# A streaming encoder step on one core: which activation tables are loaded, and where the loads are asked for

## The chip, the cores and the metric

One core of one Trainium2 chip runs the whole program in one launch. The metric is the device time of one execution in microseconds (us), the median of several runs; smaller is better. Engines: PE (TensorE) multiplies matrices into PSUM, DVE (VectorE) and POOL (GpSimd) do elementwise work, ACT (ScalarE) computes functions such as Exp, Ln, Sigmoid, Tanh and Silu and also copies and squares, SP (SyncE) issues DMA transfers. ScalarE evaluates its functions from a table set; an instruction that the profile calls ACT_TABLE_LOAD puts another set in place. Copy, Square and Identity run under every set that this trace shows in use.

## The reference, cut to what matters

1088 tokens (a prompt of 1024 and a chunk of 64) go through two layers of width 1024, in fp32. Each layer is

```
h = rmsnorm(x, g);  p = h @ w_in
x = x + concat(mixer_1(p), mixer_2(p)) @ w_out
x = x + swiglu(rmsnorm(x, g2))
```

and a last rmsnorm closes the step. Layer 0 mixes with windowed attention (A) and RWKV-7 (B), layer 1 with chunk-band attention (C) and a convolution module (D). The parts that use ScalarE's tables:

```
rmsnorm:  xf * rsqrt(mean(xf * xf) + 1e-6)
B:        decay = exp(-exp(-softplus(-(w0 + tanh(wd) @ w2)) - 0.5));  a = sigmoid(a0 + ad @ a2);  g = sigmoid(gd) @ g2
          kk = kk / max(sqrt(sum(kk * kk)), 1e-12);  y = (y - mean) * rsqrt(var + 64e-5) * ...
A, C:     softmax
D:        u = pd[:, :512] * sigmoid(pd[:, 512:]);  zn = (z - mean) * rsqrt(var + 1e-5) * ...;  silu(zn)
swiglu:   silu(h @ wg) * (h @ wu) @ wd
```

## The kernel before, in words

Activations lie feature-major: 128 features on the partitions, 1088 tokens along the free dimension, in three token groups of 384, 384 and 320. The program is written out by hand, one instruction stream for each engine, ordered by semaphores. Five places matter; the stretches are those of the profile.

**Weight stages** (`pe_stage`, `act_stage`, `pool_stage`). A weight tile is loaded by SP, split by ScalarE (`w_hi`, L425) and POOL (`w_lo`, L459), and multiplied in three passes by TensorE (L331 to L333). Two tiles are in work in two sets of PSUM banks, so TensorE can go one tile ahead of DVE's evacuation.

**Norms** (`act_rstd`, L564 to L572). Sums of squares go through TensorE (L386) and DVE (L561); ScalarE then makes the reciprocal root of three token groups as Ln, Ln, Ln, Exp, Exp, Exp with a scale of -0.5. Norm 0 opens layer 0, norms 1 and 3 stand ahead of the feed-forward parts, norm 2 opens layer 1, norm 4 closes the step. In the stages of norms 0 to 3, DVE needs the result for the evacuation of the first tile; after norm 4 there are only 24 multiplications on DVE (L2057) and the stores.

**Sigmoid and Tanh ahead of RWKV** (`act_squash`, L831 and L832), in the last step of the first weight stage.

**RWKV** (L835 to L1431), four pairs of heads, each as three waves in four phases. `over_pairs` calls `pre(0)`, `main(0, None)`, and then for each pair m the four phases and `main(m + 1, m)`; the last call is `main(None, 3)`. ScalarE's part of `pre` is Sigmoid (`decay_gate`, L861), Square (L849), Sigmoid (`rate_gate`, L870), Copy (L853), Identity (`key_rate`, L878), Ln (`norm_log`, L884). For the pairs after the first the same steps lie in the last phase of the pair before (L935 to L948, here called the boundary), between a copy of `h_all` (L940) and of y (`store_y`, L922). `main` is Exp (L898), Exp (L900), Exp (L901), Square of the mean-free y (L905), Exp (L907), and for the pair that ends Ln (L910) and Exp (L913). TensorE's small products with 363 columns (L982, `spread`) feed these: gates, norms, mean, variance, bonus. DVE's long run of `main` (L1273 to L1300) takes their results; its L1283 waits for the third Exp of the pair (`exp_ready`, L907).

**Attention C** (`att_act`, L1567 to L1622, and `ln_root`, L1773). 36 steps, in each of them Exp and copies on ScalarE (L1578, L1597, L1606). At step 31 `ln_root` adds Ln and Exp over 1088 tokens for module D; at the end four Silu follow (L1782). Ahead of the steps a dummy Exp (L1618) brings its table in.

What sets the loads: the program's builder follows which set is loaded and puts a load ahead of an operation whose function that set lacks; a set can also be asked for by name. Unasked, Ln came from one set and Exp from another.

Of the kernel before, what the change touches and what calls it, by code (L numbers as in the profile page):

```python
# [65 lines left out]
LN_EPS = 1e-5  # L66
DECAY = float(np.exp(-0.5))
TAPS = 31
N_CONST = 19 * 16
UW = 2 * (TAPS - 1) + NT  # L70
ZW = UW - (TAPS - 1)
# [47 lines left out]
def trunk(nc, d):  # L119

    ctx = ExitStack()
    with ctx:
# [440 lines left out]

        def act_rstd(act, norm):  # L564

            for g, (c0, cn) in enumerate(GROUPS):
                act.wait_ge(sm["stat_read"], norm * NG + g + 1)
                act.activation(rstd[:, c0:c0 + cn], rstd[:, c0:c0 + cn], ACT.Ln).then_inc(sm["ms_ready"], 1)
            for g, (c0, cn) in enumerate(GROUPS):
                act.wait_ge(sm["ms_ready"], norm * NG + g + 1)  # L570
                act.activation(rstd[:, c0:c0 + cn], rstd[:, c0:c0 + cn], ACT.Exp, scale=-0.5)\
                   .then_inc(sm["rstd_ready"], 1)  # L572
# [262 lines left out]
        def rwkv_act(act):  # L835

            def key_squares(p):

                if p:
                    act.wait_ge(sm["bonus_done"], p)  # L840
                    act.wait_ge(sm["ab_done"], 9 * p)
                    act.wait_ge(sm["hat_ready"], 3 * p)
                key_square(p)
                key_scaled(p)

            def key_square(p):
                if p:
                    act.wait_ge(sm["yb_done"], 3 * p - 1)
                act.activation(kk_[:, 0:W1], key_tile(p), ACT.Square, scale=rw_par[:, p, 2:3])\  # L849
                   .then_inc(sm["ksq_ready"], 1)  # L850

            def key_scaled(p):
                act.activation(bt_[:, 0:W1], key_tile(p), ACT.Copy, scale=rw_par[:, p, 2:3])\  # L853
                   .then_inc(sm["kks_ready"], 1)

            def decay_gate(p):

                if p:
                    act.wait_ge(sm["tm_done"], 9 * p)
                act.wait_ge(sm["low_done"], 2 * p + 1)  # L860
                act.activation(thirds(at_rt[:, 0, 0:W1]), PS[:, 0:3, 0:G3], ACT.Sigmoid, bias=rw_par[:, p, 0:1])\  # L861
                   .then_inc(sm["sg_ready"], 1)

            def rate_gate(p):

                if p:
                    act.wait_ge(sm["yb_done"], 3 * p - 1)
                act.wait_ge(sm["low_done"], 2 * p + 2)
                bank = 0 if p else 3
                act.activation(thirds(bonus[:, 0:W1]), PS[:, bank:bank + 3, 0:G3], ACT.Sigmoid, bias=rw_par[:, p, 1:2])\  # L870
                   .then_inc(sm["sg_ready"], 1)

            def key_rate(p):

                act.wait_ge(sm["sg_ready"], 2 * p + 2)
                if p == 0:
                    act.wait_ge(sm["gated"], 1)
                act.activation(kh[:, 0:W1], bonus[:, 0:W1], ACT.Identity, scale=rw_par[:, p, 3:4],  # L878
                               bias=rw_par[:, p, 7:8]).then_inc(sm["affine_ready"], 1)

            def norm_log(p):

                act.wait_ge(sm["ss_done"], p + 1)
                act.activation(thirds(kk_[:, 0:W1]), PS[:, 0:3, 0:G3], ACT.Ln, bias=rw_eps[:, 0:1])\  # L884
                   .then_inc(sm["log_ready"], 1)

            def pre(p):
                decay_gate(p)
                key_square(p)
                rate_gate(p)  # L890
                key_scaled(p)
                key_rate(p)
                norm_log(p)

            def main(p, f):
                if p is not None:
                    act.wait_ge(sm["log_ready"], 2 * p if p else 1)
                    act.activation(kk_[:, 0:W1], kk_[:, 0:W1], ACT.Exp, scale=-0.5).then_inc(sm["root_ready"], 1)  # L898
                    act.wait_ge(sm["cum_ready"], p + 1)
                    act.activation(pinv[:, 0:W1], kt_[:, 0:W1], ACT.Exp, scale=DECAY).then_inc(sm["exp_ready"], 1)  # L900
                    act.activation(at_rt[:, 0, 0:W1], at_rt[:, 0, 0:W1], ACT.Exp, scale=-DECAY)\  # L901
                       .then_inc(sm["exp_ready"], 1)
                if f is not None:
                    act.wait_ge(sm["mean_done"], f + 1)
                    act.activation(thirds(y_var), PS[:, 3:6, 0:G3], ACT.Square).then_inc(sm["yc_ready"], 1)  # L905
                if p is not None:
                    act.activation(at_rt[:, 1, 0:W1], kt_[:, 0:W1], ACT.Exp, scale=-DECAY).then_inc(sm["exp_ready"], 1)  # L907
                if f is not None:
                    act.wait_ge(sm["var_done"], f + 1)
                    act.activation(thirds(y_var), PS[:, 0:3, 0:G3], ACT.Ln, scale=1.0 / HD, bias=rw_eps[:, 1:2])\  # L910
                       .then_inc(sm["log_ready"], 1)
                    act.wait_ge(sm["log_ready"], 2 * f + 3 if p is not None else 2 * PAIRS)
                    act.activation(y_var[:, :], y_var[:, :], ACT.Exp, scale=-0.5).then_inc(sm["vroot_ready"], 1)  # L913

            def phase(m, back, front):
                qb = None if back is None else 3 * m + back
                qf = None if front is None else 3 * m + front

                def store_y():
                    act.wait_ge(sm["yb_done"], qb + 1)  # L920
                    for blk, n, c0 in wave_runs(back):
                        ins = act.activation(  # L922
                            at_rt[:, 1, c0:c0 + n * P].rearrange("p (b a c) -> p b a c", a=2, c=CHUNK),
                            PS[:, 6:8, blk * CHUNK:(blk + n) * CHUNK].rearrange("p a (b c) -> p b a c", c=CHUNK),
                            ACT.Copy)
                    ins.then_inc(sm["y_stored"], 1)

                if front == 1:
                    act.wait_ge(sm["rw_loaded"], 16)
                if front is not None:  # L930
                    for blk in range(WAVE):
                        act.wait_ge(sm["tm_done"], 3 * qf + (blk + 1))
                        act.activation(tm[front % 2][blk][:, :, :], PS[:, TM_BANKS[blk], :].rearrange("p (a b) -> p a b", a=4),
                                       ACT.Copy).then_inc(sm["tm_ready"], 1)
                if front is None and m + 1 < PAIRS:  # L935
                    key_squares(m + 1)
                    decay_gate(m + 1)
                if back is not None:
                    act.wait_ge(sm["mh_done"], qb + 1)
                    act.activation(h_all[:, :, :].rearrange("p (b a) c -> p b a c", a=2),  # L940
                                   PS[:, 4:6, WAVE * HD:2 * WAVE * HD].rearrange("p a (b c) -> p b a c", c=HD),
                                   ACT.Copy).then_inc(sm["hbd_ready"], 1)
                if front is None:
                    if m + 1 < PAIRS:
                        rate_gate(m + 1)
                        norm_log(m + 1)
                        key_rate(m + 1)
                    store_y()  # L948
                    return
                act.wait_ge(sm["akv_done"], qf + 1)  # L950
                act.activation(akv[front % 2][:, :, :, :].rearrange("p h b c -> p (h b c)"), PS[:, 1, 0:6 * HD],
                               ACT.Copy).then_inc(sm["akv_ready"], 1)
                for l in range(LEVELS - 1):
                    for h in range(2):
                        act.wait_ge(sm["y_done"], 10 * qf + (2 * l + h + 1))
                        act.activation(y_sb[:, h, :, :].rearrange("p b c -> p (b c)"),
                                       PS[:, 2 * h, 0:WAVE * CHUNK], ACT.Copy).then_inc(sm["ysb_ready"], 1)
                    if l == 3 and back is not None:
                        store_y()

            over_pairs(pre, main, phase)
# [605 lines left out]
        def att_act(act, cfg):  # L1567
# [47 lines left out]
                    ln_silu(act, range(1, 4))  # L1615

            if cfg["norm"]:
                act.activation(ln_r[:, 0:1], ident[:, 0:1], ACT.Exp)  # L1618
                each_step((scale, OUT_LAG), (evac, TURN_LAG), (exps, 0), (lambda n: norm(n) if n == ROOT_STEP else None, 0),
                          (lambda n: norm(n) if n != ROOT_STEP else None, TURN_LAG))  # L1620
            else:
# [568 lines left out]
```

## Time and profile before

| | us |
|---|---|
| median of 3 runs | 2994.2 |
| lowest, highest | 2987.2, 2996.8 |
| profiled execution, its own time | 2993.34 |
| its span, first to last instruction | 2991.6 |
| ScalarE busy in the span | 776.6 (26%) |
| TensorE busy in the span | 2795.5 (93%) |
| mean granted TensorE clock | 0.976 |

The span is what the trace covers; the execution's own time has 1.7 us around it. Busy time of TensorE is modelled from pipelined records. A row of the timeline gives start, duration, engine, line, output and inputs, and in brackets how long the engine sat idle before it and what released it. The granted clock is a share of 2.4 GHz.

### The profile page before, as it was taken

Reading aid. Unit: us, or ns where it says so; the run is one execution under the profiler, and the core shown is the slowest. Engines: PE = TensorE matmul, PEld = TensorE weight load, DVE = VectorE, ACT = ScalarE, POOL = GpSimd, SP = SyncE. Lnnn points to the kernel's source line nnn. Section 1 sums busy time; section 2 is a strip of 40 time slices with the busy share of each in tenths; the row PEclk is TensorE's granted clock in tenths of the full one; section 3 lists DMA queues with packets and bytes.
Section 4 is the critical chain, followed back from the end, with each engine's and each line's share of the span. In section 5 each row is a group of like instructions: output and inputs, shape, how many; then the busy total and the mean of one; then the engine's idle time right before and its main releaser. Section 6 shows DMA issues by size and latency. Waiting matters only on the chain.

```text
span 2991.6 us, 58330 instructions
## 1 busy us (share of the span) xinstructions
PE 2795.5 (93%) x24001; PEld 2647.4 (88%) x24001; DVE 1168.6 (39%) x2252; ACT 776.6 (26%) x1468; POOL 830.4 (28%) x628
## 2 busy tenths in 40 slices
PE   7997877788899999999999999887999999999997
PEld 6996765575899999999999999766999999999996
DVE  5137676654332221112123599964142121221223
ACT  4003334426332121121122310356041221211211
POOL 2121000001343232232236422221632332332345
PEclk9998999998999999999999999998999999999998
DMA  6594000000211111111111211202111111111112
GB/s 153 59 62 44 4 3 2 3 7 17 96 35 39 53 42 44 48 42 43 50 40 44 105 47 51 88 1 75 43 43 41 51 37 48 43 42 49 43 41 76
DMA packets 54147, 138.67 MB, mean 46 GB/s; under 512 B 7392, under 2 KB 23392, under 8 KB 53728
## 3 DMA queue, kind: packets, MB, share of 16 engines
q1 hardware_dynamic: 53984, 136.31, 18.0%
q8 instruction: 124, 2.03, 0.3%
q14 instruction: 39, 0.32, 0.0%
HBM read 119.71 MB, written 16.59 MB: 46 GB/s over the span
## 4 chain that ended last, share of the span: by engine, by line
PE 79%; issue 8%; DVE 6%; ACT 4%; POOL 1%; SPq 1%; DMA 1%; POOLq 0%; ACTq 0%; DVEq 0%
PE PS L331 22%; PE PS L333 22%; PE PS L332 22%; PE PS L1492 2%; PE PS L1089 1%; PE PS L982 1%; DVE h_lo L503 1%; PE PS L1559 1%; POOL w_lo L459 1%; PE PS L1533 1%; SPq L1829 1%; PE PS L1101 1%; PE PS L1039 1%; DVE xx L1420 1%; PE PS L1104 1%
## 5 line engine op out<-in xcount | busy, mean ns | idle before, releaser
L331 PE MATMUL PS<-h_hi,w_hi 128*128 128x384 f32 (+1 forms) x3456 | 1134.5, 328 | 37.5 <-DVE h_lo L503 26.1
L332 PE MATMUL PS<-h_lo,w_hi 128*128 128x384 f32 (+1 forms) x3456 | 1132.3, 328 | 0.0
L333 PE MATMUL PS<-h_hi,w_lo 128*128 128x384 f32 (+1 forms) x3456 | 1132.2, 328 | 0.0
L459 POOL TENSOR_TENSOR w_lo<-w_raw,w_hi 128x1024 fp32r<-128x1024 f32 (+2 forms) x208 | 474.2, 2280 | 1087.4 <-ACT w_hi L425 1087.4
L331 PEld LDWEIGHTS PS<-h_hi,w_hi 128*128 128x128 f32 x3456 | 652.4, 189 | 39.9 <-issue 38.1
L332 PEld LDWEIGHTS PS<-h_lo,w_hi 128*128 128x128 f32 x3456 | 652.3, 189 | 0.3
L333 PEld LDWEIGHTS PS<-h_hi,w_lo 128*128 128x128 f32 x3456 | 652.3, 189 | 0.0
L425 ACT ACTIVATE w_hi<-w_raw 128x1024 fp32r<-128x1024 f32 (+2 forms) x208 | 202.0, 971 | 889.3 <-PE PS L333 852.8
L333 PE MATMUL PS<-hid_hi,w_lo 128*128 128x384 f32 (+1 forms) x1056 | 346.9, 329 | 0.0
L331 PE MATMUL PS<-hid_hi,w_hi 128*128 128x384 f32 (+1 forms) x1056 | 346.7, 328 | 0.0
L332 PE MATMUL PS<-hid_lo,w_hi 128*128 128x384 f32 (+1 forms) x1056 | 346.6, 328 | 0.0
L750 DVE TENSOR_TENSOR x<-PS,x 128x384 f32 (+2 forms) x240 | 128.4, 536 | 543.7 <-PE PS L333 538.1
L578 DVE TENSOR_TENSOR gate_t<-PS,rstd 128x384 f32<-128x384 f32 x144 | 76.2, 535 | 413.6 <-PE PS L333 407.3
L578 DVE TENSOR_TENSOR up_t<-PS,rstd 128x384 f32<-128x384 f32 x144 | 77.1, 535 | 379.8 <-PE PS L333 379.8
L738 POOL TENSOR_TENSOR hid_lo<-hid_t,hid_hi 128x384 f32 (+1 forms) x132 | 128.6, 975 | 317.3 <-ACT hid_hi L728 317.3
L332 PEld LDWEIGHTS PS<-hid_lo,w_hi 128*128 128x128 f32 x1056 | 198.3, 188 | 0.0
L333 PEld LDWEIGHTS PS<-hid_hi,w_lo 128*128 128x128 f32 x1056 | 198.3, 188 | 0.0
L331 PEld LDWEIGHTS PS<-hid_hi,w_hi 128*128 128x128 f32 x1056 | 198.3, 188 | 0.0
L1739 DVE SCALAR_TENSOR_TENSOR zc<-u_buf,conv_par,zc 128x1118 f32<-128x1118 f32 x116 | 192.6, 1660 | 3.1
L728 ACT ACTIVATE hid_hi<-hid_t 128x384 f32 (+1 forms) x132 | 67.1, 508 | 436.7 <-DVE hid_t L714 436.7
L694 ACT ACTIVATE gate_t<-gate_t 128x384 f32<-128x384 f32 x132 | 66.6, 508 | 365.9 <-DVE gate_t L578 365.9
L972 POOL TENSOR_TENSOR m_diag<-eye,decay_end 128x384 f32<-128x384 f32 x12 | 12.6, 1051 | 362.5 <-DVE xx L1387 195.4
(261 smaller groups left out, 2711.0 us busy)
## 6 DMA issues: line engine op xcount, KB each, us to landing
w_raw<-in_w_gu SPq DMA_DIRECT2D x88, 512.0 KB, 3.5
w_raw<-in_w_d SPq DMA_DIRECT2D x48, 384.0 KB, 3.1
w_raw<-in_w_e SPq DMA_DIRECT2D x20, 512.0 KB, 6.2
w_raw<-in_w_o SPq DMA_DIRECT2D x20, 512.0 KB, 3.4
x<-in_x SPq DMA_DIRECT2D x4, 1536.0 KB, 9.4
x_home<-x SPq DMA_DIRECT2D x1, 4352.0 KB, 13.3
w_raw<-in_w_oe SPq DMA_DIRECT2D x8, 512.0 KB, 6.3
w_raw<-in_w_d SPq DMA_DIRECT2D x16, 256.0 KB, 2.7
```

Source lines behind the costliest of these rows:

```text
L331: pe.matmul(out, w_h, a_h, start=k == 0, stop=False)
L332: pe.matmul(out, w_h, a_l, start=False, stop=False)
L333: last = pe.matmul(out, w_l, a_h, start=False, stop=k == kn - 1)
L425: act.activation(w_hi[slot][:, 0:kn, :], w_raw[slot][:, 0:kn, :], ACT.Copy).then_inc(sm["w_hi_ready"], 1)
L459: pool.tensor_tensor(w_lo[slot][:, 0:kn, :], w_raw[slot][:, 0:kn, :], w_hi[slot][:, 0:kn, :].bitcast(F32), ALU.subtract).then_inc(sm["w_lo ...
L578: ins = dve.tensor_tensor(out, PS[:, NG * slot + g, 0:cn], rstd[:, c0:c0 + cn], ALU.mult)
L694: act.activation(gate_t[:, g, 0:cn], gate_t[:, g, 0:cn], func).then_inc(sm["gate_ready"], 1)
L728: act.activation(hid_hi[:, ds(j, 1), c0:c0 + cn], hid_t[:, g % 2, 0:cn], ACT.Copy)\
L738: pool.tensor_tensor(hid_lo[:, ds(j, 1), c0:c0 + cn], hid_t[:, g % 2, 0:cn], hid_hi[:, ds(j, 1), c0:c0 + cn].bitcast(F32), ALU.subtract).t ...
L750: dve.tensor_tensor(x[:, ds(i, 1), c0:c0 + cn], PS[:, NG * slot + g, 0:cn], x[:, ds(i, 1), c0:c0 + cn], ALU.add).then_inc(sm["evac_done"], 1)
L1492: last = pe.matmul(PS[0:rows, col // 512, col % 512:col % 512 + cn], cfg["q"](m)[halves[h], b * P:b * P + rows], src(h, c0, cn), start=Tru ...
L1739: ins = dve.scalar_tensor_tensor(zc[:, :], u_buf[:, m, t:t + ZW], weight, zc[:, :], ALU.mult, ALU.add)
```

## The change

A constant names the set that holds both Ln and Exp. It is asked for by name ahead of the waits of each norm, in RWKV's `pre` behind `rate_gate`, at each boundary behind `rate_gate`, and in attention C in place of the dummy Exp. At each boundary the set of Sigmoid is asked for ahead of `key_squares`, before the waits of `decay_gate`.

```diff
--- before.py
+++ after.py
@@ -66,6 +66,7 @@
 LN_EPS = 1e-5
 DECAY = float(np.exp(-0.5))
 TAPS = 31
+LOG_EXP = "natural_log_exp_and_others"
 N_CONST = 19 * 16
 UW = 2 * (TAPS - 1) + NT
 ZW = UW - (TAPS - 1)
@@ -563,6 +564,7 @@
 
         def act_rstd(act, norm):
 
+            act.preload_act_table_set(LOG_EXP)
             for g, (c0, cn) in enumerate(GROUPS):
                 act.wait_ge(sm["stat_read"], norm * NG + g + 1)
                 act.activation(rstd[:, c0:c0 + cn], rstd[:, c0:c0 + cn], ACT.Ln).then_inc(sm["ms_ready"], 1)
@@ -888,6 +890,7 @@
                 decay_gate(p)
                 key_square(p)
                 rate_gate(p)
+                act.preload_act_table_set(LOG_EXP)
                 key_scaled(p)
                 key_rate(p)
                 norm_log(p)
@@ -933,6 +936,7 @@
                         act.activation(tm[front % 2][blk][:, :, :], PS[:, TM_BANKS[blk], :].rearrange("p (a b) -> p a b", a=4),
                                        ACT.Copy).then_inc(sm["tm_ready"], 1)
                 if front is None and m + 1 < PAIRS:
+                    act.preload_act_table(ACT.Sigmoid)
                     key_squares(m + 1)
                     decay_gate(m + 1)
                 if back is not None:
@@ -943,6 +947,7 @@
                 if front is None:
                     if m + 1 < PAIRS:
                         rate_gate(m + 1)
+                        act.preload_act_table_set(LOG_EXP)
                         norm_log(m + 1)
                         key_rate(m + 1)
                     store_y()
@@ -1615,7 +1620,7 @@
                     ln_silu(act, range(1, 4))
 
             if cfg["norm"]:
-                act.activation(ln_r[:, 0:1], ident[:, 0:1], ACT.Exp)
+                act.preload_act_table_set(LOG_EXP)
                 each_step((scale, OUT_LAG), (evac, TURN_LAG), (exps, 0), (lambda n: norm(n) if n == ROOT_STEP else None, 0),
                           (lambda n: norm(n) if n != ROOT_STEP else None, TURN_LAG))
             else:
```

## Rows read from the trace of the kernel before

**Rows 1.** The page, part 4: the chain that ended last, by engine.
```profile
PE 79%; issue 8%; DVE 6%; ACT 4%; POOL 1%; SPq 1%; DMA 1%; POOLq 0%; ACTq 0%; DVEq 0%
```

**Rows 2.** Busy time by stretch: us, then PE, PEld, DVE, ACT, POOL, PEclk, DMA share, GB/s.
```profile
270.00:684.00 414.00, 313.61 (x8637) 249.94 (x8637) 267.18 (x583) 157.73 (x267) 12.68 (x13) 0.93 0.02 4
...
890.00:1640.00 750.00, 749.90 (x4542) 749.59 (x4542) 167.49 (x304) 147.37 (x230) 245.67 (x170) 1.00 0.14 44
```

**Rows 3.** Groups by line, ScalarE: busy us, mean ns, idle before.
```profile
L571 ACT ACT_TABLE_LOAD x5 | 6.4, 1283 | 0.1
```

**Rows 4.** Timeline, RWKV's first pair: start us, us, engine, line; idle before in brackets.
```profile
273.37 1.20 ACT L853 ACTIVATE bt__93<-pb,rw_par 128x1089 f32<-128x1089 f32 x1
...
275.77 1.28 ACT L884 ACT_TABLE_LOAD   x1
...
277.07 1.17 ACT L884 ACTIVATE kk__97<-PS,rw_eps 128x1089 f32<-128x1089 f32 x1
...
281.57 1.10 ACT L901 ACTIVATE at_rt<-at_rt 128x1089 f32<-128x1089 f32 x1
...
282.57 1.10 ACT L907 ACTIVATE at_rt<-kt__92 128x1089 f32<-128x1089 f32 x1
...
283.70 1.29 DVE L1283 TENSOR_TENSOR kt__92<-kh,pinv 128x1089 f32<-128x1089 f32 x1 [0.44 <-ACT at_rt L907]
```

**Rows 5.** Timeline, first boundary between pairs; the last row is of the second.
```profile
360.79 1.28 ACT L861 ACT_TABLE_LOAD   x1 [2.16 <-PE PS L982]
...
363.30 2.10 PE L982 MATMUL PS<-pb,wa 64*128 64x363 f32 x6 [1.04 <-ACT at_rt L861]
...
372.54 1.28 ACT L898 ACT_TABLE_LOAD   x1
...
372.57 3.65 PE L982 MATMUL PS<-at_rt,centre 128*128 128x363 f32 x6 [0.65 <-ACT at_rt L922]
...
376.85 1.06 ACT L905 ACTIVATE y_var<-PS 128x1089 f32<-128x1089 f32 x1
...
378.94 1.29 DVE L1283 TENSOR_TENSOR kt__92<-kh,pinv 128x1089 f32<-128x1089 f32 x1 [1.40 <-ACT at_rt L907]
...
471.33 2.10 PE L982 MATMUL PS<-at_rt,centre 128*128 128x363 f32 x6 [0.65 <-ACT at_rt L922]
```

**Rows 6.** Timeline, end of RWKV, ScalarE.
```profile
674.70 1.28 ACT L913 ACT_TABLE_LOAD   x1
```

**Rows 7.** Attention C: timeline at ln_root and near its end, then two stretches.
```profile
2044.58 1.28 ACT L1777 ACT_TABLE_LOAD   x1
...
2047.62 1.55 PE L1559 MATMUL PS<-c_pt,c_vt 128*64 128x128 f32 x12 [3.99 <-DVE cproj L1711]
...
2049.50 2.51 PE L1492 MATMUL PS<-cproj 64*128 64x512 f32 x8
...
2054.73 1.35 PE L1492 MATMUL PS<-cproj 64*128 64x512 f32 x8
...
2067.53 1.31 PE L1559 MATMUL PS<-c_pt,c_vt 128*64 128x128 f32 x20 [1.98 <-ACT c_pt L1597]
...
2044.00:2047.00 3.00, 0.00 (x0) 0.00 (x0) 0.00 (x0) 2.97 (x4) 0.00 (x0) 0.75 0.00 0
...
2064.00:2068.00 4.00, 2.02 (x32) 1.60 (x28) 0.29 (x1) 3.97 (x8) 0.29 (x1) 1.00 0.00 0
```

**Rows 8.** Timeline, ScalarE, the last norm.
```profile
2950.43 1.28 ACT L568 ACT_TABLE_LOAD   x1
...
2974.41 1.28 ACT L571 ACT_TABLE_LOAD   x1
```

**Rows 9.** Timeline, TensorE, the third tile of the first stage.
```profile
53.10 0.44 PE L331 MATMUL PS<-h_hi,w_hi 128*128 128x384 f32 x1 [0.98 <-DVE pb L578]
```

**Rows 10.** Timeline, ScalarE, ahead of RWKV.
```profile
260.94 1.28 ACT L832 ACT_TABLE_LOAD   x1
...
266.58 1.06 ACT L425 ACTIVATE w_hi<-w_raw 128x1024 fp32r<-128x1024 f32 x1 [3.23 <-PE PS L333]
```

## The prediction

> **What bounds the kernel now.** I read the page of the profile first: the chain that ended last is 79% TensorE and only 4% ScalarE [rows 1]. Then the busy time by stretch, to see where those 4% can lie. The feed-forward stretch runs TensorE 749.9 of 750 us; in the RWKV stretch it is 313.6 of 414 [rows 2], so there the time is made of hand-overs between engines, and a ScalarE microsecond may count in full. The groups of ScalarE give the price of what is removed: a table load takes 1283 ns, every one of them [rows 3]. The question is not how many loads go, but which of them stand on the path. For that I followed the timeline and the chain of waits through each place where the diff changes a load.
>
> **Which loads go.** The builder puts a load ahead of an operation whose function the loaded set lacks. Before, Ln and Exp came from two sets. With one set for both, the second load of each pair goes: in act_rstd five times (L571) [rows 3], in RWKV at L898, L910 and L913 four times each, and in ln_root both. What is left are the loads asked for by name, at other places. One load is new: after act_rstd the common set is loaded, and Tanh (L831) needs another.
>
> **What a load costs where it stands.** The load at 275.77 ends at 277.05 and Ln starts at 277.07 [rows 4]; ahead of the five at L571 the engine sat idle for 0.1 us in all [rows 3]. So 1.3 us, with no other gap. Neighbouring ScalarE operations overlap by 0.1 us (L901 and L907 start 1.00 apart and take 1.10) [rows 4]; a load between two of them breaks that too, so an upper value for an independent pair is 1.4. I take 1.29, since the pairs here depend on each other. The Trainium skill (ScalarE: Activation LUTs, What ACT_TABLE_LOAD costs) adds a drain of about 1.38 us, 2.66 in all; the rows show no such gap, and the measurement decides.
>
> **RWKV's first pair (pre).** Two loads stand in the unbroken ScalarE run up to DVE's L1283, which idles 0.44 us for L907 [rows 4]. After, one load stands there (ahead of L853, in the same run). DVE has finished L1280 by then in either case, with its own start moved by the same load. Gain 1.3; at least 0.44, at most 1.4.
>
> **The three boundaries between pairs.** (a) Sigmoid's load follows a 2.16 us idle for TensorE's product L982 [rows 5]. Asked for before L849 it fits: two operations of 1.2 us (as L853 in [rows 4]) and a load of 1.3 end 0.87 us before that product does. Sigmoid then starts 1.3 earlier. What is late next is TensorE: it idled 1.04 us for Sigmoid, and before that was busy, so the next L982 can come only about 1.1 earlier [rows 5]. Queued behind the early load are L849 and L853, 1.3 later; their readers (the norm product, then DVE's L1278) come after the next two products, in the shifted time as well. The h_all copy, behind Sigmoid, comes earlier. The second load (LOG_EXP after rate_gate) takes the place of the old load of Ln, which had its result awaited from TensorE anyway: 0. (b) L898's load, 372.54, goes: ScalarE reaches L905 by 1.1 + 1.29 = 2.4 earlier, at 374.5. But L905 reads the mean, L982 at 372.57, 3.65 us long [rows 5]; moved by 1.1 it ends at 375.1. So L905 starts at 375.2 instead of 376.85: 1.7. At the second boundary the same product took 2.10 [rows 5], and there the 2.4 stand. DVE's L1283, which idled 1.40 us for L907 [rows 5], follows. Sum: 1.7 + 2.4 + 1.7 (the third taken as the first) = 5.8. Ends: three times 1.1 (only TensorE's part) = 3.3, and three times 2.6 = 7.8. (c) The loads at L910 and L913 here are hidden: DVE reads their result only after the long run behind L1283.
>
> **RWKV's end.** For the last pair no such run covers it: L913's load at 674.70 is on the path [rows 6], while L910's came before its wait. Gain 1.3, ends 0 and 1.4.
>
> **Attention C.** ln_root runs load, Ln, load, Exp, in a row; behind it on ScalarE stands the scale copy, for which DVE and then TensorE wait: TensorE idles 3.99 us [rows 7]. Both loads go, 2.6 us; TensorE still idles 1.4, so all of it counts. Moreover, in that idle time the granted clock fell from 2.4 to 1.2 GHz (0.75 over 2044 to 2047, half of it), and L1492 then took 2.51 instead of 1.35 [rows 7]. In the same stage an idle of 1.98 us passed at full clock [rows 7] (before 2067.53; granted 1.00 from 2064 to 2068). With 1.4 us of idle I expect no fall. That gives L1492's 1.16 back and about 0.5 of the matmuls around it (0.15 on each of two transposes, some on the start), an estimate from their lengths at both levels: 1.6. Ends for the clock: 0 and 2.2. At the stage's start the load now stands behind the barrier, where the first Exp waits for TensorE's scores and DVE in any case, and a dummy operation goes: 0, at worst the whole 1.3.
>
> **The five norms.** The first load of norms 1 to 4 already runs before its wait: for the last one at 2950.43, 20 us early [rows 8]. So only the second goes. In the feed-forward and input stages that is covered by a whole tile of matmuls, see the 749.9 of 750 [rows 2]: 0. For norm 0, TensorE waited 0.98 for DVE's pb, which comes after the copies of vec_sb, not after ScalarE [rows 9]: 0, at most 0.98. For the last norm nothing covers it: the load at 2974.41 lies between Ln and the 24 closing DVE operations [rows 8]. Gain 1.3.
>
> **Tanh's new load.** It pushes Sigmoid (load 260.94) by 1.3; ScalarE then idled 3.23 us for TensorE [rows 10]. Cost 0, with 1.9 us left; without that cover, 1.3.
>
> **Sum.** 1.3 + 5.8 + 1.3 + 2.6 + 1.6 + 1.3 = 13.9 us. The profiled execution took 2993.3 (span 2991.6 and 1.7 around it), so 2979.4; the median of the runs shown lies 0.9 above it, and I forecast 2980.3.
>
> **Rivals.** (1) The gain is partly eaten: each boundary gives only TensorE's 1.1, since DVE's chain or the mean at the low clock takes over, and in attention C the clock falls all the same. 1.3 + 3.3 + 1.3 + 2.6 + 1.3 = 9.8 us, 2984.4. For it: two waits end close together at L905. Against: DVE idles 1.40 before L1283. Chance 0.25; about half of it reads as no change, since a measurement of this kernel tells 0.3% (9 us) from nothing. (2) The clock moves elsewhere: the same product took 3.65 or 2.10 us by the granted level [rows 5], and every shift in RWKV may change which ones are slow, 1.6 us each; three of them either way give 2975 to 2985. Chance 0.13. (3) The builder keeps its own loads and the named ones come on top: the one in pre and the one in attention C then cost 1.3 each, 2994 to 2997. Against: it tracks the loaded set already (no load at attention A's Exp). Chance 0.03. (4) Slower: the common set, which this trace never loads, lacks Copy. Then every step of attention C, 36 of them, alternates Copy and Exp with two loads of 1.28, 92 us on ScalarE. With half of it exposed the time is 2980 + 46 = 3026; the sign turns once 14 us of it are. Against: Square and Copy run in this trace under Sigmoid's, Ln's and Exp's sets with no load of their own. Chance 0.02. The Trainium skill (ScalarE: Activation LUTs, Table sets: the hidden batching unit) says that cheap functions such as copy are in every set; no row here shows it for this one. (5) Each load on the path is worth twice its row, because the emptied pipeline is paid for elsewhere: of the loads that go or move off the path 1 stands in pre, 6 at the boundaries, 1 at RWKV's end, 2 in ln_root and 1 in the last norm; 11 x 2.6 = 29 us, 2965. The gap of 0.02 us behind the load at 275.77 [rows 4] leaves no room for it. The drain that the Trainium skill names (ScalarE: Activation LUTs, What ACT_TABLE_LOAD costs) would act in this way. Chance 0.02.
>
> **Numbers.** The forecast keeps 0.55. Faster by over 0.3%: 0.55, half of rival 1 (0.13), 0.08 of rival 2, rival 5: 0.78. Within 0.3%: 0.12, 0.04 and rival 3: 0.19. Slower: 0.01 of rival 2 and rival 4: 0.03. The range goes from 2973 (rival 2's low end, and 2 us of run spread) to 2988 (rival 1 and 3.6 us of it; the runs shown spread from 2987.2 to 2996.8).
>
> **What would show it.** Right: one load between L870 and L853 and none at L898; L861 with no load after its wait and TensorE's second L982 with no idle before it; L905 starting at the end of the mean product where that is slow; TensorE idle near 1.4 us at ln_root and clock 1.00 after it; 1.3 us less between the last Ln and the first closing operation; two loads at L831 and L832 and the same idle end at 266.6. Wrong: a load after any wait in RWKV, loads before Copies, or a RWKV stretch that is shorter by less than 6 us.

## The result, and the profile after

| us | before | after |
|---|---|---|
| median, runs beside each other | 2995.28 (6 runs) | 2969.14 (6 runs) |
| lowest | 2987.2 | 2966.79 |
| profiled execution, its own time | 2993.34 | 2966.96 |
| its span | 2991.6 | 2965.2 |
| mean granted TensorE clock | 0.976 | 0.980 |
| table loads in the trace | 45 | 27 |

The ratio of after to before is 0.9923 with a 95% interval of 0.9905 to 0.994: 23 us faster, 18 to 28. The forecast was 13.9 us and 2980.3, the range 2973 to 2988: the sign is right, the size is not, and the result lies below the range. One of the six runs of after was disturbed (3848.7 us, mean granted clock 0.748) and is left out of the ratio.

Every step that the prediction named is in the trace. First RWKV's first pair (timeline: start us, us, engine, line; lines after L67 have moved by 1 to 5):

```profile
273.34 1.28 ACT L893 ACT_TABLE_LOAD   x1
...
276.93 1.15 ACT L886 ACTIVATE kk__97<-PS,rw_eps 128x1089 f32<-128x1089 f32 x1
278.11 1.11 ACT L901 ACTIVATE kk__97<-kk__97 128x1089 f32<-128x1089 f32 x1
...
282.25 1.29 DVE L1288 TENSOR_TENSOR kt__92<-kh,pinv 128x1089 f32<-128x1089 f32 x1 [0.43 <-ACT at_rt L910]
```

One load is left, Exp (L901) follows Ln (L886) with nothing between, and DVE's product starts at 282.25 where before's started at 283.70 [rows 4].

The same view of the first boundary:

```profile
354.39 1.28 ACT L939 ACT_TABLE_LOAD   x1
...
358.74 1.17 ACT L863 ACTIVATE at_rt<-PS,rw_par 128x1089 f32<-128x1089 f32 x1 [0.75 <-PE PS L987]
...
360.13 2.10 PE L987 MATMUL PS<-pb,wa 64*128 64x363 f32 x6
...
363.51 1.28 ACT L950 ACT_TABLE_LOAD   x1
...
369.22 1.11 ACT L901 ACTIVATE kk__97<-kk__97 128x1089 f32<-128x1089 f32 x1
...
369.39 2.10 PE L987 MATMUL PS<-at_rt,centre 128*128 128x363 f32 x6 [0.65 <-ACT at_rt L925]
...
372.29 1.06 ACT L908 ACTIVATE y_var<-PS 128x1089 f32<-128x1089 f32 x1
...
374.38 1.30 DVE L1288 TENSOR_TENSOR kt__92<-kh,pinv 128x1089 f32<-128x1089 f32 x1 [0.53 <-ACT at_rt L910]
...
382.20 2.10 PE L987 MATMUL PS<-pb,g 128*128 128x363 f32 x6 [0.72 <-DVE y_mid L1302]
```

Sigmoid (L863) has no load behind its wait, the second gate product starts with no idle before it, and no load stands ahead of L901: all as forecast. One thing is not: the mean product at 369.39 took 2.10 us, not before's 3.65 [rows 5], so L908 did not have to wait for it.

The end of RWKV, `ln_root` in attention C, the last norm, and the stretch ahead of RWKV, same view:

```profile
660.90 1.17 ACT L913 ACTIVATE y_var<-PS,rw_eps 128x1089 f32<-128x1089 f32 x1 [2.19 <-PE PS L987]
662.10 1.11 ACT L916 ACTIVATE y_var<-y_var 128x1089 f32<-128x1089 f32 x1
...
2023.48 1.10 ACT L1780 ACTIVATE ln_r<-ln_r 128x1088 f32<-128x1088 f32 x1
2024.61 1.11 ACT L1782 ACTIVATE ln_r<-ln_r 128x1088 f32<-128x1088 f32 x1
...
2026.35 0.88 PE L1564 MATMUL PS<-c_pt,c_vt 128*64 128x128 f32 x12 [1.28 <-DVE cproj L1716]
...
2028.04 1.35 PE L1497 MATMUL PS<-cproj 64*128 64x512 f32 x8 [0.55 <-DVE c_vt L1709]
...
2949.30 1.28 ACT L573 ACTIVATE rstd<-rstd 128x384 f32<-128x384 f32 x3
2949.84 12.26 DVE L2062 SCALAR_TENSOR_TENSOR x<-x,gains,rstd 128x384 f32<-128x384 f32 x24 [0.95 <-ACT rstd L573]
...
259.78 1.28 ACT L833 ACT_TABLE_LOAD   x1
...
262.21 1.28 ACT L834 ACT_TABLE_LOAD   x1
...
266.42 1.06 ACT L426 ACTIVATE w_hi<-w_raw 128x1024 fp32r<-128x1024 f32 x1 [1.80 <-PE PS L334]
```

At `ln_root` TensorE idles 1.28 us instead of 3.99, and the products behind it (L1497) take 1.35 instead of 2.51 [rows 7]. Behind the last norm DVE idles 0.95, where before it idled 2.37:

```profile
2976.26 12.26 DVE L2057 SCALAR_TENSOR_TENSOR x<-x,gains,rstd 128x384 f32<-128x384 f32 x24 [2.37 <-ACT rstd L571]
```

Tanh's new load is there, and the engine still waits 1.80 us for TensorE at 266.42, as it did for 3.23 [rows 10].

So where do the other 10 us come from? I matched the instructions of DVE and TensorE one by one in both traces and followed by how much after is ahead. Where a load went, the steps are 1.4 (pre), 2.5 at each of the three boundaries, 1.3 (end of RWKV), 2.7 (`ln_root`) and 1.4 (last norm): **14 us**. Of the other 12 of 26.4, about 11 come at places where the same work ran at 1.2 GHz before and at 2.4 GHz after, mostly in steps of 1.0 to 1.7, and most of them where no load left the path; the remaining 1 is the sum of steps either way of at most 0.6, most of them inside RWKV's waves, where both ran at 2.4 GHz. Busy time of a stretch that holds one such place, ahead of norm 3 (before, the clock was low from 2188.9 to 2192.3); the window is the same in time, and the work of after is about 24 us ahead in it. First before, then after (us, then PE, PEld, DVE, ACT, POOL, PEclk, DMA share, GB/s):

```profile
2160.00:2195.00 35.00, 31.25 (x176) 29.66 (x175) 21.79 (x31) 16.03 (x29) 14.76 (x12) 0.95 0.10 30
```

```profile
2160.00:2195.00 35.00, 31.98 (x191) 30.68 (x190) 12.72 (x21) 11.92 (x19) 10.50 (x7) 1.00 0.14 46
```

The step at that place is 1.5 us, in a stretch where the prediction puts the worth of a load at nothing.

### The profile page after: what moved, and what is told of

Same layout as the page of the kernel before. It is cut to its first block, busy times and chain, and to the rows that moved or that the text cites. A ratio compares the mean times of both kernels' runs of the same rounds, so it can differ in the third digit from the quotient of the medians.

```text
span 2965.2 us, 58310 instructions
## 1 busy us (share of the span) xinstructions
PE 2786.7 (94%) x24001; PEld 2642.1 (89%) x24001; DVE 1166.6 (39%) x2252; ACT 753.0 (25%) x1449; POOL 829.7 (28%) x628
## 4 chain that ended last, share of the span: by engine, by line
PE 79%; issue 8%; DVE 7%; ACT 4%; POOL 1%; SPq 1%; DMA 1%; POOLq 0%; DVEq 0%; ACTq 0%
PE PS L332 22%; PE PS L334 22%; PE PS L333 22%; PE PS L1094 1%; PE PS L1497 1%; DVE h_lo L504 1%; PE PS L987 1%; POOL w_lo L460 1%; PE PS L1564 1%; PE PS L1538 1%; SPq L1834 1%; PE PS L1106 1%; DVE xx L1425 1%; PE PS L1058 1%; DMA w_raw<-in_w_oe 1%
## 5 line engine op out<-in xcount | busy, mean ns | idle before, releaser
L752 DVE TENSOR_TENSOR x<-PS,x 128x384 f32 (+2 forms) x240 | 128.3, 535 | 544.3 <-PE PS L334 538.9
L521 POOL TENSOR_TENSOR gate_t<-x 128x384 f32 (+3 forms) x96 | 78.4, 817 | 115.2 <-DVE x L752 114.8
```

The lines of the kernel that those rows point to most:

```text
L521: pool.tensor_tensor(sq_t[:, g, 0:cn], x[:, ds(i, 1), c0:c0 + cn], x[:, ds(i, 1), c0:c0 + cn], ALU.mult).then_inc(sm["sq_done"], 1)
L752: dve.tensor_tensor(x[:, ds(i, 1), c0:c0 + cn], PS[:, NG * slot + g, 0:cn], x[:, ds(i, 1), c0:c0 + cn], ALU.add).then_inc(sm["evac_done"], 1)
```

## The experiments

Three theories. A: only the loads on the path count. B: the loads, and on top the TensorE clock, which falls less often when the engine's idle times are shorter. C (the prediction's rival 5): a load on the path is worth twice its row. "Low-clock time" below is (1 - mean granted clock) x 2 x span, the time that TensorE spent at 1.2 GHz; each run lists its clock to 0.001, which is 6 us of low-clock time, so only means over runs are used. All runs were compared with the kernel before on the same chip.

**1. The norms' request alone.**

```diff
         def act_rstd(act, norm):
+            act.preload_act_table_set(LOG_EXP)
```

> The asks in the norms alone, RWKV and attention C as before. Theory A (only loads on the path count, the clock's low stretches fall as they fall): 1.3 to 1.6 us faster, all of it between the last Ln and the closing operations. Theory B (the gain is the loads, and the TensorE clock that a shorter idle keeps up): also 1.3 to 1.6, because no idle of TensorE elsewhere gets shorter; the low-clock tiles at 885 and 2189 us stay. Theory C (a load on the path is worth twice its 1.28): 2.7.

Measured: 2991.02 us beside 2993.54, ratio 0.9991 (0.998 to 1.0001), which separates none of the three from the others. The last rows of the timeline, of this kernel and of the one of experiment 4, which keeps the second load:

```profile
2969.45 12.26 DVE L2059 SCALAR_TENSOR_TENSOR x<-x,gains,rstd 128x384 f32<-128x384 f32 x24 [0.95 <-ACT rstd L573]
```

```profile
2967.64 1.28 ACT L572 ACT_TABLE_LOAD   x1
...
2969.49 12.26 DVE L2060 SCALAR_TENSOR_TENSOR x<-x,gains,rstd 128x384 f32<-128x384 f32 x24 [2.37 <-ACT rstd L572]
```

The idle ahead of the closing work differs by 1.42 us for one load. That speaks against C.

**2. RWKV's three requests alone** (pre, and both at the boundary).

> The three asks in RWKV alone. Theory A: 1.4 for the first pair, 2.25 to 2.5 at each boundary up to DVE's run, 1.3 at the end: 9.5 to 10 us, RWKV and attention A together shorter by no more than that. Theory B: the same 10 plus 3 to 6 from gates and products that run at 2.4 instead of 1.2 GHz (second product with the gate weights of a pair, start of attention A): 13 to 16. Theory C: about 20.

Measured: 2978.61, ratio 0.9947 (0.9927 to 0.9968): 15 us, most of the change, and by the interval 10 to 22, which holds A's, B's and C's forecasts alike.

**3. Attention C's request alone.**

```diff
-                act.activation(ln_r[:, 0:1], ident[:, 0:1], ACT.Exp)
+                act.preload_act_table_set(LOG_EXP)
```

> The ask in attention C alone. Theory A: 2.6 to 2.7 us, at the root's step. Theory B: 2.7 and about 1.5 more, because TensorE idles 1.3 instead of 4.0 us there and the products after it run at the full clock: 4.2. Theory C: 5.3.

Measured: 2987.87, ratio 0.9981 (0.9968 to 0.9995). The timeline at `ln_root`:

```profile
2043.49 1.11 ACT L1776 ACTIVATE ln_r<-ln_r 128x1088 f32<-128x1088 f32 x1
2044.63 1.11 ACT L1778 ACTIVATE ln_r<-ln_r 128x1088 f32<-128x1088 f32 x1
...
2046.38 0.88 PE L1560 MATMUL PS<-c_pt,c_vt 128*64 128x128 f32 x12 [1.29 <-DVE cproj L1712]
```

TensorE idles 1.29 instead of 3.99 [rows 7]: 2.70 for two loads, 1.35 each. C would need twice that.

The clock behind this idle time settles one part of B. Stretch behind it, busy time as above, of a kernel that keeps both loads (5, below) and of this one:

```profile
2036.00:2046.00 10.00, 7.28 (x42) 5.35 (x44) 6.48 (x16) 6.64 (x14) 1.28 (x1) 0.66 0.00 1
```

```profile
2044.00:2054.00 10.00, 8.16 (x73) 6.03 (x74) 7.14 (x18) 7.89 (x18) 2.00 (x2) 1.00 0.00 1
```

All fourteen traces agree: in the seven whose kernels have the two loads (before and experiments 1, 2, 4, 5, 9, 12) the idle time is 3.98 to 3.99 us and the clock falls to 1.2 GHz there, in the seven without them (the change three times and experiments 3, 8, 10, 11) it is 1.28 to 1.29 us and the clock stays at 2.4.

**4. RWKV without the early request for Sigmoid, and 5. that request alone.** The edit of 5:

```diff
                 if front is None and m + 1 < PAIRS:
+                    act.preload_act_table(ACT.Sigmoid)
```

> RWKV without the early ask for Sigmoid's set: its load comes after the wait again, at the three boundaries. Against the kernel with all three asks, theories A and B: slower by about 0.9 at each boundary, 2.6 in all (TensorE was the next limit). A load still stands between TensorE's gate product and Sigmoid; the gain at L908 and DVE's run is 1.3 to 1.6 a boundary instead of 2.25 to 2.5. Theory C: slower by 7.7.

> The early request for Sigmoid's set alone, at three boundaries; all other loads as before. A, loads alone: L861 starts with no load behind its wait and the second gate product 1.1 us earlier, three times: 3.3 us, 2990. B, loads and clock: the same 3.3 and up to as much again where TensorE's shorter idle keeps it at full clock, 2987 to 2990.

Measured: 4 gave 2986.38 beside 2993.54, ratio 0.9972 (0.9958 to 0.9986); 5 gave 2987.32 beside 2989.44, ratio 0.9991 (0.9979 to 1.0003). The timeline of 5 at the first boundary:

```profile
355.89 1.28 ACT L936 ACT_TABLE_LOAD   x1
...
360.24 1.17 ACT L861 ACTIVATE at_rt<-PS,rw_par 128x1089 f32<-128x1089 f32 x1 [0.76 <-PE PS L983]
...
377.26 1.29 DVE L1284 TENSOR_TENSOR kt__92<-kh,pinv 128x1089 f32<-128x1089 f32 x1 [1.40 <-ACT at_rt L907]
```

The early load does what it should (matched with before, the kernel gets ahead by 0.81 us at DVE's L1394 and by 1.1 at the step behind it, at each of the three boundaries), and the old load at L898 still leaves DVE idle for 1.40. Alone it can't be told from no change; in medians 4 and 5 give 7.2 and 2.1 us, and both together, in 2, 14.9. Between 4 and 2 that is 7.8, where A and B said 2.6 and C 7.7; the means are 7.0 apart, give or take 5.6 (two standard errors), and low-clock time is 11.7 us higher in 4, so this pair does not decide. The parts 1, 2 and 3 add up to 2.5 + 14.9 + 5.7 = 23.1, near the measured gain; each is uncertain by 3 to 6 us, so the agreement shows little. Against before on the same chip the mean low-clock time fell by 5.6, 22.1, 9.7 and 10.4 us in 1 to 4; in 5, where TensorE's idle of 1.04 us went at three boundaries, it rose by 4.3.

**6 and 7. The change itself, twice more.**

> The changed kernel once more, for a narrower interval and a second trace of the same code. Both theories: 2966 to 2973 us, ratio 0.992. Under B the time that TensorE spends at the low clock is again near 120 us (before: near 158); under A it need not differ from before's.

> The changed kernel once more, beside the three that follow. Ratio to before between the two measured so far: 0.992 to 0.995, 2966 to 2974 us.

Measured: 2972.34 beside 2989.44, ratio 0.9947 (0.993 to 0.9963), and 2977.04 beside 2992.56, ratio 0.994 (0.992 to 0.996); the second lies above the 2966 to 2974 that were expected. The same program ran from 2965.99 to 2986.91 us. The profiled execution of 6 took 2982.42, 15.5 more than the one above, with the same 27 loads; its first boundary:

```profile
370.20 3.58 PE L987 MATMUL PS<-at_rt,centre 128*128 128x363 f32 x6 [0.65 <-ACT at_rt L925]
...
373.82 1.08 ACT L908 ACTIVATE y_var<-PS 128x1089 f32<-128x1089 f32 x1 [0.62 <-PE PS L987]
...
375.93 1.29 DVE L1288 TENSOR_TENSOR kt__92<-kh,pinv 128x1089 f32<-128x1089 f32 x1 [1.27 <-ACT at_rt L910]
...
383.75 3.47 PE L987 MATMUL PS<-pb,g 128*128 128x363 f32 x6 [2.98 <-DVE y_mid L1302]
```

and its stretch around norm 3, busy time as above:

```profile
2160.00:2195.00 35.00, 31.25 (x173) 29.66 (x173) 23.15 (x36) 19.41 (x36) 11.50 (x8) 0.95 0.09 30
```

The mean product has 3.58 again, where the other execution had 2.10, and here L908 waits for it; this boundary's step is then 1.76 us and not 2.5. In 7, whose first and third mean products are slow, the steps are 1.72, 2.5 and 1.54. Norm 3's stretch is back at 0.95, as before. Matched instruction by instruction, the 15.5 us between these two executions of one program lie nearly all where the granted clock differs. So about 11 of the 12 us in the first pair of profiles are of this kind: they belong to the execution, and to the change only in so far as its mean shifts. Over all runs the mean was 2992.6 us with 153.7 us of low-clock time before (72 runs) and 2973.9 with 132.0 after (20 runs). A straight line through the 72 gives 0.32 us of time for each us of low-clock time, one through the 20 gives 0.30. Against before on the same chip, mean low-clock time fell by 14.7 us in 6 and by 16.9 in 7.

**8 and 9. Unread products on TensorE in RWKV's idle times**, 33 in all, added to the change (8) and to the kernel before (9):

```diff
+            def keep_warm(n):
+                for _ in range(n):
+                    pe.matmul(PS[:, 7, 0:384], head_ones[:, :], sa_mask[:, :, :].rearrange("p a c -> p (a c)"),
+                              start=True, stop=True)
...
                     spread(centre[:, :], slice(0, P), at_rt[:, 1, 0:W1], 3).then_inc(sm["mean_done"], 1)
+                    keep_warm(2)
...
                     spread(head_ones[:, :], slice(0, P), y_var, 0).then_inc(sm["var_done"], 1)
+                    keep_warm(1)
+                if f is None:
+                    keep_warm(8)
...
                 if f is not None:
+                    keep_warm(1 if p is not None else 4)
                     pe.wait_ge(sm["ymid_ready"], f + 1)
...
+                if f is not None and p is not None:
+                    keep_warm(2)
```

> The changed kernel, and 33 products more on TensorE into a PSUM bank that nobody reads (each 384 columns, about 0.7 us at full clock), put into its idle times in RWKV: 8 ahead of the first bonus product, 2 behind each mean product, 1 behind each variance product, 1 (4 for the last pair) ahead of the gate product that waits for y, 2 ahead of the next pair's transposes. They compute nothing that is used. B: the low-clock time falls by 25 to 45 us and the time by 0.3 us for each, so 7 to 13 us faster than the change: 2957 to 2963. A, the clock does not matter to the end: the same time as the change, 2968 to 2972, or slower by up to 5 us where an extra product is in the way.

> The kernel before with the same 33 products and none of the change: all 45 loads stay. B: the clock's part of the gain comes without removing a load, 8 to 20 us faster than before, 2974 to 2986. A: no gain, 2990 to 3000.

Measured: 8 gave 2966.64 (5 runs, 2964.54 to 2970.96), ratio to before 0.9926 (0.9911 to 0.9941), beside 0.9947 for the change on the same chip; 9 gave 2983.41 beside 2989.44, ratio 0.998 (0.9969 to 0.9991), with all 45 loads in place. The stretch of RWKV, busy time by stretch, of the profiled executions of 8 and of the change (6, the lowest of its three):

```profile
270.00:690.00 420.00, 343.58 (x8854) 269.57 (x8856) 277.92 (x653) 157.01 (x308) 15.04 (x21) 0.96 0.03 7
```

```profile
270.00:690.00 420.00, 332.37 (x8704) 261.03 (x8704) 274.08 (x625) 149.38 (x280) 13.89 (x17) 0.90 0.03 7
```

The clock of the stretch is 0.95 or 0.96 in all four traces with the 33 products and 0.90 to 0.93 in the ten without. A is refuted: in 9 time goes, by an interval that leaves out no change, when the clock is kept up and no load is removed. Matched with before, the trace of 9 gains 8.8 us where before ran at 1.2 GHz and it did not, and loses 2.5 where it was the other way round. B's size was too high: 8 missed its 2957 to 2963, and 9 gained 6 us and not 8 to 20. Mean low-clock time fell by 35 us in 9 (148.8 to 113.8) and the mean time by 6.5, which is 0.18 us for each, not 0.3; against the change, 8 gives 0.18 as well. The products' own time is in these figures.

**10. Unread products ahead of the two output projections only, and 11. both sets:**

```diff
+            for _ in range(7):
+                pe.matmul(PS[:, 4, 0:384], head_ones[:, :], sa_mask[:, :, :].rearrange("p a c -> p (a c)"),
+                          start=True, stop=True)
             pe_stage(pe, 1, h_hi, h_lo, h_groups_first(pe, 1))
...
             pe_stage(pe, S_IN[1] + 1, h_hi, h_lo, h_groups_first(pe, 4))
```

(the three new lines stand ahead of both calls).

> The changed kernel, and 7 unread products on TensorE (384 columns each) in the idle 5.2 us ahead of each of the two output-projection stages, behind attention A and behind attention C; nothing in RWKV. In the trace of the change these stages start at the low clock for 10.2 and 13.7 us, and TensorE is their bound. B (time at the low clock counts, half of it where TensorE is the bound): those stretches shrink to 3 to 7 us each and the time by 5 to 9 us, 2961 to 2966. A (the clock costs nothing in the end): no gain, 2967 to 2973.

> The changed kernel with both sets of unread products, 33 in RWKV and 14 ahead of the output projections. B: the 4 us of the one and the 5 to 9 us of the other add up, 2957 to 2962 us, and the time at the low clock falls from about 93 to about 75 us. A: 2967 to 2973.

Measured: 10 gave 2974.48, ratio 0.9939 (0.9923 to 0.9954), beside 0.994 for the change (7); 11 gave 2967.19 (5 runs, 2966.81 to 2968.5), ratio 0.9913 (0.9899 to 0.9927). The 5 to 9 us of B did not come. Timeline of 10 at both stages (the first behind attention A, the rest behind attention C), then DVE's x of the second from the view of one tile:

```profile
776.12 1.42 DVE L752 TENSOR_TENSOR x<-PS,x 128x384 f32 x3 [5.97 <-DMA x<-in_x]
...
2056.02 6.43 PE L1924 MATMUL PS<-sa_mask,head_ones 128*128 128x384 f32 x14 [0.62 <-DVEq L313]
2061.99 0.63 PE L332 MATMUL PS<-h_hi,w_hi 128*128 128x384 f32 x1
...
2071.66 1.02 DVE L752 TENSOR_TENSOR x<-PS,x 128x384 f32 x2 [4.24 <-DMA x<-x_home]
```

```profile
L1892 SPq DMA_DIRECT2D x<-x_home x3: 573/1218/1257, 2056.0 to 2057.9; - x3
...
DMA to landing us min/median/max: 7.4/11.1/13.4
```

DVE's first evacuation (L752) adds the product to x, and it waits for x's transfer here, not for TensorE: issued from 2056.0 to 2057.9, the latest of them can land at 2057.9 + 13.4 = 2071.3, and DVE starts at 2071.66. The low clock of the first tile lies beside that transfer, so giving it back brings next to nothing. I had taken TensorE for the only bound there. Behind attention C all three traces of the change wait for the transfer as well; behind attention A two of them do, and in the first one DVE waits 4.25 us for TensorE, so there TensorE can be the bound. Besides, the 7 products took 6.43 us, more than the 5.2 of idle that they were to fill. 11's 2967.19 lies at the lower end of A's 2967 to 2973, not in B's 2957 to 2962.

**12. The kernel before with both sets.**

> The kernel before with the same 47 unread products, all 45 loads kept. Its distance to the run of the change with the same products is what the loads are worth with the clock held up in both. B: 14 us (the sum of the loads' own steps in the trace), so about 2972 to 2977 us. C, a load is worth twice: 25 us or more apart.

Measured: 2987.59, ratio 0.9983 (0.9972 to 0.9993); 20.4 above experiment 11, between B's 14 and C's 25, and well above the 2972 to 2977 that B said: here the 47 products took 44 us of low-clock time away and 4.7 of time, 0.10 for each. The mean low-clock times of 12 and 11 are not equal after all, 109.5 and 93.7: at 0.10 to 0.32 us each, those 15.8 us are worth 2 to 5, which leaves 15 to 19 for the loads. By itself this run does not settle it; the steps in experiments 1 and 3 (1.42 and 1.35 a load) do, and they come again between the traces of 12 and 11: 2.5, 1.5 (with a slow mean product) and 2.5 at the boundaries, 2.7 at `ln_root`, 1.4 behind the last norm.

The best version is 8 or 11: medians 2966.64 and 2967.19 where the change itself had 2972.34 and 2977.04 on the same chips. The ten runs have a standard deviation of 1.7 us, the change's twenty 6.9. The unread products change no output.

## Why the prediction was wrong

**What held.** Which loads stand on the path, and the price of one. Pre: forecast 1.3, found 1.4. RWKV's end: 1.3 and 1.3. `ln_root`: 2.6 and 2.7. Last norm: 1.3 and 1.4. Tanh's new load: 0 and 0. The Trainium skill (ScalarE: Activation LUTs, What ACT_TABLE_LOAD costs) has a drain of about 1.38 us on top of each load; no run here shows it, 2.70 for two loads in experiment 3 is what the rows of the loads alone give.

**The smaller miss: the boundaries, 1.7 + 2.4 + 1.7.** The prediction held L905 back at the end of a slow mean product in the first and third. In the profiled execution of after that product was fast in all three, and the steps were 2.5 each, 1.7 us more in all. Where it was slow (the first of experiment 6, the first and third of 7), the steps were 1.76, 1.72 and 1.54. So the mechanism held and its two prices were right; the prediction took the level of one execution as a property of the place.

**The step that failed: the clock, 1.6 us in attention C alone.** That term itself was right (1.5 behind `ln_root`, and the clock stayed up there in all seven traces without the loads). What was missing is the rest. Rival 2 had "the clock moves elsewhere" as three moves of 1.6 us either way, with a mean of nothing. The runs show two other things. First, the mean is not nothing: low-clock time falls by 21.7 us from before to after (153.7 to 132.0), which at 0.10 (experiment 12) to 0.32 (the line) is 2 to 7 us. With 14 us of loads that gives 16 to 21, and the means over all runs are 18.7 apart. Second, the spread: one program gave 2965.99 to 2986.91, so a single pair of profiles can show 12 us of clock (26.4 - 14), and a comparison with few runs more gain (0.9923) than the next two (0.9947, 0.994). The range's lower end allowed 2 us for it. So part of the miss is the luck of the five runs compared: by the means, 6 and 7 gained 16.3 and 15.3 us, not far from 13.9, and 7's median of 2977.04 lies in the range. Of the 20 runs of after half lie under 2973, half above: the forecast's 2980.3 is 7.4 above their median of 2972.9, and the mis-sized part is this term.

**The rivals.** Rival 5 had nearly the right time, 2965, by a wrong mechanism: a load is worth its row, 1.35 to 1.42. Rival 1 fell: each boundary gave 1.5 to 2.5, not 1.1, which is what the early request alone gives (experiment 5). Rivals 3 and 4 fell with the first view of the trace: no load more than asked for, none at a copy.

**How low-clock time is priced.** The Trainium skill (TensorE: Matmul & The Clock Gate, HAM oscillation — how this bites in real kernels) counts half of the time at the low clock as lost, in a matmul kernel of its own. The runs here give 0.30 to 0.32 by the lines and 0.10 to 0.18 for time given back by the unread products (12, 9 and 8): part of that time lies where TensorE is not what ends last, as experiment 10 shows at the start of a stage, where a transfer does.

What stays open is what decides, in one execution of a program, which of RWKV's hand-overs fall to 1.2 GHz; apart from `ln_root`, the traces show where, not why there. Nor was it tried whether fewer than 33 unread products would do.

## What to carry to other kernels

Price a table load by its row and by what waits behind it: 1.35 to 1.42 us where the next operation waits, nothing where the engine waits anyway. In a stage made of hand-overs, count a second term: a change that shortens TensorE's idle times can also give back part of the low-clock time. It did at `ln_root` (3.99 to 1.29 us of idle, in every trace) and did not with the early request for Sigmoid alone (experiment 5). The size of this term varies from execution to execution by as much as the change is worth. So measure such a change with many runs, list the clock of each, and compare time against clock before explaining a difference by the edit.

## What the runs showed of the hardware that was not expected

The same instructions, with the same loads, took 2966.96 and 2982.42 us in two executions, with mean granted clocks of 0.980 and 0.972. In both, the mean product at the first boundary followed an idle of 0.65 us; once it took 2.10 us and once 3.58, so the length of the idle just ahead of a product does not decide its level. And work that computes nothing made the kernel faster: with 33 products that nobody reads the clock of the RWKV stretch is 0.95 to 0.96, without them 0.90 to 0.93, and the standard deviation of the change's runs goes from 6.9 us to 1.7 (with the runs of experiment 11). On the kernel before it does not fall: 3.9 us without them, 3.9 with them (experiments 9 and 12).
